# The last expert's down projection in two column halves with banks of their own, in a mixture-of-experts diffusion step

**Trace summary.** How to read it: one execution, slowest core, us unless ns; L and a number is a source line. 1 busy time by engine, 2 the same in 40 slices (tenths; PEclk the granted TensorE clock), 3 DMA queues, 4 the chain that set the end, 5 groups by cost and what they waited for, 6 DMA issues and landing times.

```text
span 1487.8 us, 34845 instructions
## 1 busy us (share of the span) xinstructions
PE 1462.4 (98%) x16289; PEld 882.3 (59%) x16289; DVE 431.3 (29%) x688; ACT 321.7 (22%) x532; POOL 40.4 (3%) x57
## 2 busy tenths in 40 slices
PE   7999999999999999999999999999999999999997
PEld 4876798999779889443543543443444444444344
DVE  1564554444864694211011011101101101102032
ACT  2454443334764553200000000000000000000011
POOL 0000000000010010100000000000000000000100
PEclk9999999999999999999999999999999999999999
DMA  9599688665459116999999999999999999999991
GB/s 362 192 349 389 242 301 322 239 243 181 159 204 346 74 58 234 342 417 419 417 418 417 407 418 418 409 417 419 410 416 418 409 416 415 414 416 411 415 419 67
DMA packets 122722, 499.89 MB, mean 336 GB/s; under 512 B 9727, under 2 KB 16046, under 8 KB 91854
## 3 DMA queue, kind: packets, MB, share of 16 engines
q1 hardware_dynamic: 112622, 477.98, 80.7%
q0 software_dynamic: 4560, 15.35, 2.9%
q10 hardware_dynamic: 5392, 4.29, 0.9%
HBM read 484.71 MB, written 12.87 MB: 334 GB/s over the span
## 4 chain that ended last, share of the span: by engine, by line
PE 62%; DVE 1%; ACT 0%; issue 0%; DVEq 0%; ACTq 0%
PE banks L791 61%; DVE arena L2423 0%; PE banks L1300 0%; PE banks L1284 0%; DVE ring L2176 0%; ACT arena L1841 0%; ACT arena L1725 0%; ACT arena L1726 0%; DVE xT L1892 0%; DVE arena L2190 0%; DVE arena L2386 0%; PE banks L1400 0%; DVE hT L2393 0%; DVEq L134 0%; ACT hT L1459 0%
## 5 line engine op out<-in xcount | busy, mean ns | idle before, releaser
L791 PE MATMUL banks<-pieces,arena 128*32 128x256 f32 (+2 forms) x11520 | 868.0, 464 | 0.0
L791 PEld LDWEIGHTS banks<-pieces,arena 128*32 128x32 f32 x11520 | 374.1, 110 | 493.2 <-issue 378.1
L2328 DVE TENSOR_TENSOR arena<-arena,banks 128x1152 f32<-128x1152 f32 (+1 forms) x16 | 24.9, 1554 | 735.5 <-PE banks L791 693.5
L1782 ACT ACTIVATE arena<-banks 128x1152 f32<-128x1152 f32 (+1 forms) x16 | 20.7, 1291 | 649.8 <-PE banks L791 649.8
L791 PE MATMUL banks<-input_high,dense_high 128*128 128x256 f32 x352 | 99.3, 282 | 0.0
L791 PE MATMUL banks<-input_high,dense_low 128*128 128x256 f32 x352 | 99.2, 282 | 0.0
L791 PE MATMUL banks<-input_low,dense_high 128*128 128x256 f32 x352 | 98.6, 280 | 0.0
L2039 DVE TENSOR_TENSOR dense_low<-ring,dense_high 128x1024 fp32r<-128x1024 f32 x66 | 78.9, 1223 | 19.5 <-ACT dense_high L1589 19.4
L1589 ACT CAST dense_high<-ring 128x1024 fp32r<-128x1024 f32 x66 | 68.8, 1047 | 17.6 <-DMA ring<-in_ffn_w 10.5
L791 PEld LDWEIGHTS banks<-input_high,dense_high 128*128 128x128 f32 x352 | 66.8, 190 | 7.7 <-issue 7.5
L791 PEld LDWEIGHTS banks<-input_low,dense_high 128*128 128x128 f32 x352 | 66.1, 188 | 0.0
(11 more groups left out here) (281 smaller groups left out, 1323.2 us busy)
## 6 DMA issues: line engine op xcount, KB each, us to landing
pieces<-in_moe_w SPq DMA_DIRECT2D x240, 1024.0 KB, 12.4
pieces<-in_moe_w SPq DMA_DIRECT2D x128, 768.0 KB, 11.4
ring<-in_w_ada SPq DMA_DIRECT2D x24, 2048.0 KB, 13.5
ring<-in_ffn_w SPq DMA_DIRECT2D x15, 2048.0 KB, 11.9
ring<-in_hg_w_f SPq DMA_DIRECT2D x4, 2048.0 KB, 8.4
expert_rows<-arena POOLq DMA_DIRECT2D x13, 512.0 KB, 10.3
ring<-in_mla_w_o SPq DMA_DIRECT2D x2, 2048.0 KB, 20.0
ring<-in_hg_w_i SPq DMA_DIRECT2D x2, 2048.0 KB, 8.3
```

The source lines that it names most:

```text
L791: return pe.matmul(o_, lhsT=l, rhs=r, start=start, stop=stop, skip_group_check=True)
L1782: act.activation(e_silu[:, 0:TG * width].rearrange("p (t n) -> p t n", t=TG), gate_place[:, :, 0:width], ACT.Silu).then_inc(esilu, 1)
L2328: dve.tensor_tensor(e_hid[:, 0:TG * width].rearrange("p (t n) -> p t n", t=TG), e_silu[:, 0:TG * width].rearrange("p (t n) -> p t n", t=TG ...
```

**Timings so far.**

| | before |
|---|---|
| median of 3 runs | 1489.49 us |
| profiled execution | 1489.72 us, span 1487.8 us |
| granted TensorE clock | 0.999 of full speed |
| TensorE matmul busy | 1462.4 us (98%), 16289 records |
| TensorE weight loads busy | 882.3 us (59%), 16289 records |
| VectorE, ScalarE busy | 431.3 us (29%), 321.7 us (22%) |
| DMA | 499.89 MB, mean 336 GB/s |

**Computes.**

```python
def moe_swiglu(h, router, w1, w3, w2):
    probs = jax.nn.softmax((h @ router).astype(F32), axis=-1)
    top_p, top_i = lax.top_k(probs, TOP_K)
    top_p = top_p / jnp.sum(top_p, axis=-1, keepdims=True)
    combine = jnp.sum(jax.nn.one_hot(top_i, N_EXPERTS, dtype=F32) * top_p[..., None], axis=-2)
    out = jnp.zeros_like(h)
    for e in range(N_EXPERTS):
        out = out + combine[..., e:e + 1].astype(h.dtype) * swiglu(h, w1[e], w3[e], w2[e])
    return out
...
        xp = xp + mp[..., 5, :] * fp
        xs = xs + ms[..., 5, :] * fs
    y_prompt = rmsnorm(xp, final_norm)
    y_sample = rmsnorm(xs, final_norm)
```

**Change tried.** Expert 7's down products of both stages are made by `last_downs` in two halves of 512 output columns, the first half in bank 6 and the second in bank 7. A product has 128 moving columns instead of 256 and there are twice as many. For the first stage (6 pieces, loaded as before) both halves are made from each piece; for the second, four pieces hold four rows of the first 512 columns, and four those of the second. Once the first four pieces are used, VectorE gates the first half; TensorE spreads it after the fifth piece (token group 0) and after the sixth (group 1), both in banks 0 to 3, and VectorE adds each to `x_tok`. The second half goes through the same steps after the last piece. `gate_cols` is laid out to fit.

```diff
--- before.py
+++ after.py
@@ -626,6 +626,7 @@
         def ada_rows(group):
             return (ada_rows_start, ada_rows_start, ada_rows_mla, ada_rows_ffn, ada_rows_ffn, ada_rows_z)[group]
 
+        SPREAD_AT = ((0, 0), (0, 4))
         H_TURNED = (bank[4], bank[5], bank[6], bank[4])
         ROT_BANK = (bank[5], bank[6])
         UQ_UNITS = HEADS // 8 * 3
@@ -656,6 +657,13 @@
                 lo, width = HALVES[n % NSB]
                 dst = piece_at(q)
                 src = a["moe_" + kind][0, bass.ds(e, 1)]
+                if (kind, n) == ("w2", N_ALL - 1):
+                    half, part = divmod(i, 4)
+                    cols = slice(512 * half, 512 * half + 512)
+                    sp.dma_start(dst.rearrange("p (k n) -> p k n", k=4),
+                                 src[:, lo:lo + width, :].rearrange("e (p i k) n -> e p i k n", p=P, k=4)[:, :, part, :, cols]
+                                 .rearrange("e p k n -> p (e k) n")).then_inc(piece_landed[q % RAW], 16)
+                    return
                 if kind == "w2":
                     dst = dst.unsqueeze(1)
                     src = src[:, lo:lo + width, :].rearrange("e (p i k) n -> e p i (k n)", p=P, k=2)[:, :, i]
@@ -776,7 +784,7 @@
             again = pool.value_load(over[0:1, 0:1], min_val=0, max_val=1)
             with pool.If(again > 0):
                 pool.wait_ge(late_table, ROUNDS - 1)
-                pool.wait_ge(last_spread, G)
+                pool.wait_ge(last_spread, 2 * G)
                 for it in range(NE, ROUNDS * NE):
                     gather(it)
                 pool.wait_ge(y_stored, 64 * (ROUNDS * NE - 1))
@@ -1347,6 +1355,23 @@
                                       w[:, D * kk + 256 * jj:D * kk + 256 * jj + 256], first and t % 2 == 0, last_chunk)
                 last.then_inc(used, 1)
 
+            def last_downs(n, parts, turned):
+
+                width = HALVES[n % NSB][1] // 4
+                for i in parts:
+                    w = landed_piece(first_piece["w2", n] + i)
+                    rows, half_cols, halves = (2, D, (0, 1)) if n % NSB == 0 else (4, 512, (i // 4,))
+                    for k in range(rows):
+                        m = rows * (i % 4 if rows == 4 else i) + k
+                        for half in halves:
+                            for t in range(TG):
+                                at = width * t + 32 * m
+                                for j in range(4):
+                                    lo = half_cols * k + 512 * half * (len(halves) - 1) + P * j
+                                    last = mm(bank[6 + half][32 * j:32 * j + 32, P * t:P * t + P], turned[:, at:at + 32], w[:, lo:lo + P],
+                                              n % NSB == m == t == 0, n % NSB == NSB - 1 and m == width // 32 - 1)
+                    last.then_inc(used, 1)
+
             def landed_piece(q):
 
                 pe.wait_ge(piece_landed[q % RAW], BLOCKS_LANDED[q % RAW] + 16 * (q // RAW + 1))
@@ -1392,25 +1417,35 @@
                     downs(before, range(HALVES[before % NSB][1] // 256), hidT)
                 up(n)
             pe.wait_ge(y_taken, NE)
-            downs(N_ALL - 2, range(2), hidT)
+            last_downs(N_ALL - 2, range(2), hidT)
             pe.wait_ge(esilu, N_ALL)
             pe.wait_ge(last_onehot, 1)
             for m in range(G * TG):
                 g, t = m // TG, m % TG
                 last = pe.transpose(spread_place[:, P * m:P * m + P], last_wide[:, g, P * t:P * t + P], ident)
             last.then_inc(last_turned, 1)
-            downs(N_ALL - 2, range(2, HALVES[0][1] // 256), hidT)
+            last_downs(N_ALL - 2, range(2, HALVES[0][1] // 256), hidT)
             pe.wait_ge(ehT_taken, N_ALL)
-            downs(N_ALL - 1, range(HALVES[1][1] // 256), e_silu)
-            pe.wait_ge(spreadT_taken, 1)
-            for g in range(G):
-                pe.wait_ge(last_gated, g + 1)
+            def spread_last(half, g):
+
+                pe.wait_ge(last_gated, 2 * half + g + 1)
+                if (half, g) in ((0, 1), (1, 0)):
+                    pe.wait_ge(mixed, G + 2 * half + g)
                 for t in range(TG):
                     for j in range(4):
                         rows = slice(32 * j, 32 * j + 32)
-                        last = mm(bank[4 * g + j][:, 0:256], last_spreadT[rows, g, P * t:P * t + P],
-                                  y_gated[rows, g, 256 * t:256 * t + 256], t == 0, t == TG - 1)
+                        last = mm(bank[SPREAD_AT[half][g] + j][:, 0:P], last_spreadT[rows, g, P * t:P * t + P],
+                                  y_gated[rows, g, 256 * t + P * half:256 * t + P * half + P], t == 0, t == TG - 1)
                 last.then_inc(last_spread, 1)
+
+            last_downs(N_ALL - 1, range(5), e_silu)
+            pe.wait_ge(spreadT_taken, 1)
+            spread_last(0, 0)
+            last_downs(N_ALL - 1, (5,), e_silu)
+            spread_last(0, 1)
+            last_downs(N_ALL - 1, (6, 7), e_silu)
+            for g in range(G):
+                spread_last(1, g)
             again = pe.value_load(over[0:1, 0:1], min_val=0, max_val=1)
             with pe.If(again > 0):
                 for r in range(1, ROUNDS):
@@ -2303,7 +2338,9 @@
                     last = dve.tensor_tensor(wide, *both, ALU.add)
                 last.then_inc(last_onehot, 1)
                 for j in range(4):
-                    dve.tensor_copy(gate_cols[32 * j:32 * j + 32, :, :], gate_rows[32 * j:32 * j + 32, :, 256 * j:256 * j + 256])
+                    rows = slice(32 * j, 32 * j + 32)
+                    dve.tensor_copy(gate_cols[rows, :, :].rearrange("p g (h n) -> p g h n", h=2),
+                                    gate_rows[rows, :, :].rearrange("p g (h j n) -> p g h j n", h=2, j=4)[:, :, :, j, :])
 
             late_count = [0]
 
@@ -2381,20 +2418,22 @@
             dve.wait_ge(last_turned, 1)
             dve.tensor_copy(last_spreadT[:, :, :], spread_place[:, 0:G * TG * P].rearrange("p (g n) -> p g n", g=G)).then_inc(spreadT_taken, 1)
             dve.wait_ge(y_stored, 64 * (NE - 1))
-            dve.wait_ge(used, NPC * NE)
-            for g in range(G):
-                dve.tensor_tensor(y_gated[:, g, :].rearrange("p (t n) -> p t n", t=TG),
-                                  y_place[:, 0:TG * 256].rearrange("p (t n) -> p t n", t=TG),
-                                  gate_cols[:, g, :].unsqueeze(1).broadcast_to([P, TG, 256]), ALU.mult).then_inc(last_gated, 1)
             for half in range(2):
+                dve.wait_ge(used, NPC * NE - 4 * (1 - half))
+                cols = slice(P * half, P * half + P)
                 for g in range(G):
-                    dve.wait_ge(last_spread, g + 1)
-                    v = x_tok[:, g, 512 * half:512 * half + 512].rearrange("p (a b) -> p a b", a=2)
-                    dve.tensor_tensor(v, v, psum[:, 4 * g + 2 * half:4 * g + 2 * half + 2, 0:256], ALU.add).then_inc(mixed, 1)
+                    dve.tensor_tensor(y_gated[:, g, :].rearrange("p (t n) -> p t n", t=TG)[:, :, cols],
+                                      bank[6 + half][:, 0:TG * P].rearrange("p (t n) -> p t n", t=TG),
+                                      gate_cols[:, g, cols].unsqueeze(1).broadcast_to([P, TG, P]), ALU.mult).then_inc(last_gated, 1)
+                for g in range(G):
+                    dve.wait_ge(last_spread, 2 * half + g + 1)
+                    at = SPREAD_AT[half][g]
+                    v = x_tok[:, g, 512 * half:512 * half + 512].rearrange("p (a b) -> p a b", a=4)
+                    dve.tensor_tensor(v, v, psum[:, at:at + 4, 0:P], ALU.add).then_inc(mixed, 1)
             again = dve.value_load(over[0:1, 0:1], min_val=0, max_val=1)
             with dve.If(again > 0):
                 dve.wait_ge(mixed, G + 4)
-                dve.wait_ge(last_spread, G)
+                dve.wait_ge(last_spread, 2 * G)
                 for r in range(1, ROUNDS):
                     late_then(dve.tensor_scalar(rank_late, rank, -float(r * CAP), None, ALU.add))
                     place_onehots(rank_late).then_inc(late_ready, 1)
```

**Estimate beforehand.** TensorE was taken as the limit in the last products, with a serial tail behind them. Tail -3.0, inserted spreads +2.0, shape changes +0.5 and products +0.8 summed to +0.3 us: 1489.8 us, range 1488.0 to 1496.5.

**Outcome.** Run time went up by 0.61%.

The changed kernel has a median of 1498.85 us (1497.57 to 1499.01, 6 runs) against 1489.45 us: ratio 1.0061, 95% interval 1.005 to 1.0071, so 0.6% slower. The profiled execution took 1498.32 us, its span 1496.1 us, 8.3 us above the span of before (1487.8 us).

A forecast was written before the change was run, and what follows sets the result against it.

The forecast's parts named there:

- the term for the cut products themselves: Last expert's down products, each cut into two of 128 columns with twice the weight loads: +0.8 us, said to decide the risk.
- The weights flow at only 119 GB/s in this stretch: Last products, 1443.67 to 1474.96 us: TensorE busy without a gap, weights at 119 GB/s, so finer load pieces have slack.
- A product of 128 columns takes 27 to 28 ns a record: Cut down products: near half of 54.3 ns scaled by columns, so little is lost.
- the short burst of the recurrent scores: Recurrent scores, 32-column weights, on average 96 columns: 64 records in 1.53 us, about 20 to 24 ns each.
- The other side: Cut down products: if not sustained, 33 ns a record, 1344 records cost about 8 us more, near 1497.5 us; slower had 0.29.
- The inserted spreads cost 2.0 us: TensorE, ahead of the tail: two spreads of the first half, 48 records of 128 columns, estimated 1.6 to 2.5 us.
- the changes of tile shape 0.5: TensorE, around the inserted spreads: changes between tile shapes, estimated +0.5 us.
- The tail gets 3.0 us shorter: Serial tail after the last products: gating about 1 to 0.5 us, two additions (0.69, about 0.6) gone, spreads about 2.2 left.

**Why the prediction was wrong.**

The forecast was no change, 1489.8 us in a range of 1488.0 to 1496.5; it came to 1498.85 us against 1489.45 us, 9.4 us slower. The step that failed is the one that gave the weights, and with them everything that is loaded, slack in this stretch; in the sum it is the term for the cut products themselves, put at +0.8 us, which came to +8.7 us of the spans (5.9 of stops and 2.8 of slower or later records).

**The main cause is that TensorE ran out of instructions while the weights were still landing.** Cutting each down product of the last expert into two of 128 columns doubles the matmul and weight-load instructions per microsecond. The program fetches its instructions in packets of 16 KB (135 of them make 2.21 MB), and the changed kernel stopped after every 128 matmul records, so one block holds 128 matmuls and 128 weight loads. With products of 256 columns it lasts 128 x 54.3 ns = 6.95 us, with 128 columns about 3.7 us. While the weights flowed at 386 GB/s TensorE got a block only every 6.2 to 6.3 us, with the packet of instructions seen 2 to 2.7 us ahead of each resumption. That is enough for the kernel before, by 0.7 us a block, and it fits the trace of before, which shows no stop; the changed kernel stopped for 1.71, 1.70 and 2.52 us, 5.9 us in all. Four runs isolate it, beside 1489.69 us for the kernel before. Cutting the products of the first stage alone, which run under the traffic, in the kernel before: three stops, 1497.66 us. Cutting those of the second stage alone, which run behind it: 0.18 us of stop, 1490.33 us. Leaving the last 8 MB of weights out of the changed kernel, with all its product instructions: no stop, 1490.6 us. Leaving the first stage's products of the changed kernel whole, with its finer weight pieces: no stop, 1491.59 us. What in the fetch takes the 6.2 us stays open: the packet itself took about 1.1 us with the weights beside it and 1.0 us without.

The Trainium skill, in "Runtime: NRT & Kernel Launch", section "Instruction fetch mechanics", describes such blocks: 16 KiB, 256 instructions, which the sequencer gets by a DMA queue of its own. These runs agree, with 128 + 128 to a block. The Trainium skill also says there that the cost of crossing from one block to the next is mostly hidden; with two instructions in 29 ns beside a full weight stream it wasn't.

Point by point:

- *The weights flow at only 119 GB/s in this stretch, so loading has slack.* This is the step that failed. The number is a mean over 28 us; it was 388 GB/s to 1454 us and then nearly nothing. The weight pieces did have slack (with the old loads the same stops came, and with the finer loads and whole first-stage products none did), but the blocks of instructions, which also come through the core's DMA engines, weren't thought of.
- *A product of 128 columns takes 27 to 28 ns a record, 0.8 us lost in all; the short burst of the recurrent scores shows it.* Right as a rate: 27.9 ns over 864 records with the weights' traffic away, 0.9 us lost from the transposes to the last product. Wrong as a rate that holds here. A burst of 64 records is half a block, so it can't show how blocks are supplied. Nor did it give the rate: its 23.9 ns a record at 96 columns on average is 17% above 54.3 ns scaled to 96 columns (20.4 ns), and only plain scaling to 128 columns gives 27 ns, so that the rate came out right is in part luck. A further 1.2 us, which I put down to blocks that arrive just in time, without a test, is lost from the transposes on: the down products of the changed kernel take 39.38 us, less 4.22 of stops and 1.76 of spreads 33.4 us, against 32.2 us without the last loads and 31.3 us before.
- *The other side: small products can't be sustained, 33 ns a record, 1497.5 us.* The size was near, by luck, and the mechanism not the one seen: they are sustained whenever the instructions arrive. With the other terms of the sum the loss of 8 us gives 1497.0, not 1497.5 us. The range ended at 1496.5, below this rival's own time and 2.4 us short of the result, and all that is slower had 0.29.
- *The inserted spreads cost 2.0 us and the changes of tile shape 0.5.* Measured 1.76 us together.
- *The tail gets 3.0 us shorter.* The parts that the prediction names make only 2.5 us (gating 0.5, two additions 1.3, the last spreads 2.87 to 2.2). VectorE's tail got 3.6 us shorter, 1.25 of it from the last spreads (1.62 us), but the program gained only the 1.8 us by which TensorE's last spread comes sooner behind the last product (2.29 instead of 4.11 us). TensorE still has to read the flag and branch over its late section after that spread, and the span ends 8.4 to 9.2 us behind it in seven traces (the two kernels and five variants), with VectorE done anywhere from 2.6 to 4.7 us before the end. In the kernel before, letting TensorE go on 1.9 us later cost 2.1 us, and letting VectorE finish 2.1 us sooner gained nothing; for the changed kernel that TensorE sets the end is inferred from this. What fills those 8 us wasn't taken apart; in the kernel before, two blocks of instructions are fetched in the first half of them.

The sum of the spans: stops +5.9, products of 128 columns +2.1 behind the six transposes that stand between the second and third weight piece, and +0.7 ahead of them (0.2 of it from before the first stage's products), inserted spreads +1.8, last spread sooner -1.8, way out -0.4 (8.36 for 8.73 us): +8.3 us, as the spans show. The medians are another 1.1 us apart: 0.8 because the profiled executions aren't the median ones, 0.3 outside the span; neither was taken apart. Without the stops the change would still not pay. With the first stage's products left at 256 columns the kernel took 1491.59 us, 1.9 us over the one before: what is moved out of VectorE's tail is worth less than the two spreads and the extra records together.

**What to carry to other kernels.**

Cutting products smaller multiplies instructions: compare the time that TensorE takes for 128 matmuls and their 128 weight loads with the time that a block of instructions takes beside the DMA traffic of that very stretch, not of a mean over it. A gap whose releaser is "issue", and that comes back after the same number of records whatever the pieces are, points to a missing block. Before shortening a tail, look at what each engine still has to do after its last visible row: an engine with a branch behind its last product can be what the program waits for, though the chain of waits, which follows the last visible instruction, names another.

**What the runs showed of the hardware.**

- Blocks of instructions beside the weights: one in 6.3 us from 1444.9 to 1451.2 us at 387 GB/s (weight rows of 2 KB), and the same in the kernel with only the first stage cut at 423 GB/s (the 8 KB rows of before); one in 6.2 us in the next period, in which the weights ran out (means 297 and 248 GB/s). Without the traffic one in 3.75 us or less kept up.
- The granted clock was seen to fall behind such a stop. In the kernel with only the first stage cut it was 0.57 between 1457 and 1461 us, after TensorE had stopped for 1.28, 1.70 and 2.53 us with 3.7 us of work between the last two, that is near the lower of the two levels (1.2 of 2.4 GHz), and 1.00 from 1461 us on. Its products from 1457.07 on took 26.5 us; at the rates of the undisturbed stretches (139 records at 29 ns and 384 at 54.3 ns) they would have taken 24.9. In the profiled execution of the changed kernel, with stops of about the same length, the clock stayed at 1.00; what makes the difference is open.
- Spreads with 32-row tiles and 128 columns take 0.88 us for 24 records in the middle of the products, both changes of tile shape included.
